# Projection blocks of a hybrid encoder layer: sixteen passes with the weights' high part, then eight with the low part, and a semaphore between

## Chip, cores and metric

The kernel runs on one core of one Trainium2 chip. The metric is the device time of one execution in microseconds (us), the median of several runs. Engines are named as in the profile: PE is the matrix engine (PEld its weight loads), DVE the vector engine, ACT the scalar engine, POOL the GpSimd engine, SP the sync engine, which here only issues DMAs.

## What is computed

One layer of an encoder over 1024 frames of width 1024, in float32. The part that matters here is the first product and what feeds on it:

```python
h = rmsnorm(x, pre_mix_g[l])
proj = h @ w_in[l]                      # (1024, 1024) @ (1024, 3216)
sb_in, rw_in, gla_in = split_sizes(proj, (3 * SB_WIDTH, RW_IN_WIDTH, GLA_IN_WIDTH))
o_sb = head_rmsnorm(stick_breaking_attention(...), sb_norm_g[l], SB_HEADS)
o_rw = rwkv7_time_mix(rw_in, ...)       # token shift, then a delta-rule state over the frames
o_gla = gla_linear_attention(...)
mixed = concatenate([o_sb, o_rw, o_gla]) @ w_out[l]
x = x + rmsnorm(mixed, post_mix_g[l])
x = x + rmsnorm(square(relu(rmsnorm(x, pre_ffn_g[l]) @ w_ff1[l])) @ w_ff2[l], post_ffn_g[l])
```

## The kernel before, in words

The program has three stages: `front` (the projection, and the RWKV-7 recurrence between its blocks, about the first 524 us of the span), `heads` (attention and GLA) and `back` (output projection and feed-forward). The change touches only `front`.

**The projection.** Float32 products are made of three passes in a faster format. Each operand is cut into a high part (the value rounded to that format) and a low part (the rest): `hH` and `hL` for the normalised input, `wH` and `wL` for the weights. A pass is one matmul of a 128 x 128 weight tile with 512 columns of the input. The 3216 weight columns are taken as 26 blocks of 128 (the last has 16), for each of the two halves of 512 frames: 52 blocks, numbered n = 0 to 51 (`BLOCKS`). Blocks 0 to 9 of a half are the RWKV columns (`NRW` is 10), 10 to 25 the others. A block has eight contraction steps k, each with the three passes `wL x hH`, `wH x hL`, `wH x hH` (L1232 to L1236), 24 passes that add up in one PSUM bank `F[n % 2]`. All buffers of a block (`raw`, `wH`, `wL`, `F`, `stage`) are double, chosen by b = n % 2.

**How a block's weights come.** `load_block` (L311) loads `raw[b]`, 512 KB, on SP's queue for blocks 0 to 12 and on ACT's for the rest; it waits until `wL` of block n - 2 has been made (`w_low`), since that reads `raw`. `wH` is a rounding copy of `raw`: by ACT for blocks 0 to 9 (`weight_high`, L517), by POOL for the others (L473). `wL` is the difference of `raw` and `wH`, by POOL, in four instructions of 128 x 256 (L477 to L479). Both copies wait for the semaphore `mul`, which block n - 2's last pass raises (L1239), since those passes read the two buffers. PE waits at the start of a block for `w_low` (L1226) and for the bank (`taken`, L1228). Block 0 and block 26 also wait for `hlow` ahead of each k (L1234), since the input's low part is made meanwhile.

**How a block leaves.** ACT takes the bank into `stage` (`take_block`, L224; for the RWKV columns DVE then adds the token shift, `shift_block`, L791), and `store_block` (L324) writes it to DRAM. ACT works in its written order: for blocks 10 on, `serve` (L248) takes block n, then issues the load of block n + 3, then the store of block n - 1, before it goes on to ACT's part of the recurrence.

**The order of the work.** `projection_steps` (L1205) is a generator; a `yield` ends a step of three passes, eight steps to a block. PE places the first ten blocks in one go (L1529). After that the table `FILL` says how many steps stand at each named point of the recurrence's own matmuls. The frames are worked in four units of 256; before unit 0 stand the points p1 to p6: `low_rank` and `norms` (L1269, inside block 11), then blocks 12 to 15 and one step of block 16, then `bonuses` (L1278), which waits for `rk_product` on DVE (L921). ACT's `inverse_norms(0)` (L591 to L598) stands behind its service of block 12, and DVE's chain of L890 to L925 waits for it.

Of the kernel before, what the change touches and what calls it, by code (L numbers as in the profile page):

```python
# [15 lines left out]
KB = D // P  # L16
# [111 lines left out]
def front(nc, con, args, proj, mixed, levels_d, early_pair, left):  # L128
# [25 lines left out]
    HALF_BLOCKS = NRW + NO  # L154
# [35 lines left out]
    with ExitStack() as st:  # L190
        r = Region(nc, st, "fr")
        hH, hL = r.sb("hH", [P, KB, HALF], F32R), r.sb("hL", [P, KB, HALF], F32R)
        wH = [r.sb(f"wH{s}", [P, KB, P], F32R) for s in range(2)]
        wL = [r.sb(f"wL{s}", [P, KB, P], F32R) for s in range(2)]
        raw = [r.sb(f"raw{s}", [P, KB, P]) for s in range(2)]
# [46 lines left out]
        F = [r.bank(f"F{n}") for n in range(2)]  # L242
# [6 lines left out]
        def s(name):  # L249
            if name in left:  # L250
                return left[name][0]
            if name not in sems:
                sems[name] = r.sem(name)
            return sems[name]
# [44 lines left out]
        def turn_bank(half, g):  # L299

            return K[g % 4] if half == 0 else F[g % 2]
# [133 lines left out]
        def _(pool):  # L435
# [31 lines left out]
            def split(n):  # L467
                b = n % 2
                wd = BLOCKS[n][2]
                if n >= NRW:  # L470
                    pool.wait_ge(s(f"raw_in{b}"), 16 * (n // 2 + 1))
                    pool.wait_ge(s(f"mul{b}"), n // 2)
                    pool.tensor_copy(wH[b][:, :, 0:wd], raw[b][:, :, 0:wd]).then_inc(s(f"w_high{b}"), 1)  # L473
                elif n >= 2:
                    pool.wait_ge(s(f"mul{b}"), n // 2)
                pool.wait_ge(s(f"w_high{b}"), n // 2 + 1)
                for k in range(0, KB, 2):  # L477

                    m = pool.tensor_tensor(wL[b][:, k:k + 2, 0:wd], raw[b][:, k:k + 2, 0:wd],  # L479
                                           wH[b][:, k:k + 2, 0:wd].bitcast(F32), ALU.subtract)  # L480
                m.then_inc(s(f"w_low{b}"), 1)

            split(0)
            split(1)
            pool.memset(state[:, :, 0, :], 0.0)
# [10 lines left out]
        def _(act):  # L496
# [22 lines left out]
            def weight_high(n):  # L519
                b = n % 2  # L520
                act.wait_ge(s(f"raw_in{b}"), 16 * (n // 2 + 1))
                if n >= 2:
                    act.wait_ge(s(f"mul{b}"), n // 2)
                act.copy(wH[b][:], raw[b][:]).then_inc(s(f"w_high{b}"), 1)  # L524

            def take_block(n):
# [673 lines left out]
        def _(pe):  # L1200
# [4 lines left out]
            def projection_steps():  # L1205

                for n in range(NBL):
                    half, at, wd, mu = BLOCKS[n]
                    b = n % 2
                    if n % HALF_BLOCKS == 0:  # L1210
                        pe.wait_ge(s("scaled"), (half + 1) * XH)
                        for g in range(KB):
# [8 lines left out]
                            for q in range(XH):  # L1221
                                m = pe.transpose(turn_bank(half, g)[:, q * P:(q + 1) * P], xt[:, q, g * P:(g + 1) * P],
                                                 ident[:])
                            m.then_inc(s("turned"), 1)
                            yield
                    pe.wait_ge(s(f"w_low{b}"), n // 2 + 1)  # L1226
                    if n >= 2:
                        pe.wait_ge(s(f"taken{b}"), n // 2)  # L1228
                    if half and n < HALF_BLOCKS + 2:

                        pe.wait_ge(s("hlow"), KB + KB - 1 + b)
                    for k in range(KB):  # L1232
                        if n % HALF_BLOCKS == 0:
                            pe.wait_ge(s("hlow"), half * KB + k + 1)  # L1234
                        for q, (w, a) in enumerate(((wL, hH), (wH, hL), (wH, hH))):
                            m = pe.matmul(F[b][0:wd, :], w[b][:, k, 0:wd], a[:, k, :],  # L1236
                                          start=(k == 0 and q == 0), stop=(k == KB - 1 and q == 2))
                        if k == KB - 1:
                            m.then_inc(s(f"mul{b}"), 1)  # L1239
                        yield  # L1240

            steps = projection_steps()

# [1783 lines left out]
```

## Time and profile before

| | |
|---|---|
| time, median of 3 runs | 1546.61 us (1545.81 to 1550.59) |
| the profiled execution: its time | 1547.76 us |
| its span | 1546.0 us |
| mean granted clock of PE, share of full speed | 0.979 |
| busy share PE, PEld | 94%, 74% |
| busy share DVE, ACT, POOL | 44%, 34%, 20% |
| mean DMA traffic | 80 GB/s |

The span runs from the first to the last instruction that the profile shows; the execution's own time is 1.76 us longer. A busy share is an average over stages that differ. The matmuls of one line follow one another faster than one of them lasts, since they are pipelined, so PE's pace is read from the distance of starts, not from durations.

### The profile page before, as it was taken

Reading aid. Unit: us, or ns where it says so; the run is one execution under the profiler, and the core shown is the slowest. Engines: PE = TensorE matmul, PEld = TensorE weight load, DVE = VectorE, ACT = ScalarE, POOL = GpSimd, SP = SyncE. Lnnn points to the kernel's source line nnn. Section 1 sums busy time; section 2 is a strip of 40 time slices with the busy share of each in tenths; the row PEclk is TensorE's granted clock in tenths of the full one; section 3 lists DMA queues with packets and bytes.
Section 4 is the critical chain, followed back from the end, with each engine's and each line's share of the span. In section 5 each row is a group of like instructions: output and inputs, shape, how many; then the busy total and the mean of one; then the engine's idle time right before and its main releaser. Section 6 shows DMA issues by size and latency. Waiting matters only on the chain.

```text
span 1546.0 us, 27828 instructions
## 1 busy us (share of the span) xinstructions
PE 1454.7 (94%) x11404; PEld 1143.6 (74%) x11404; DVE 680.5 (44%) x1101; ACT 531.9 (34%) x1037; POOL 308.0 (20%) x423
## 2 busy tenths in 40 slices
PE   7989989989899899998999999999999999999997
PEld 6767767767677665554777788888888888888876
DVE  6244252565652375756464424242333424242347
ACT  5422231433323387877343303031220303021132
POOL 6664514432332142525001000000000000000000
PEclk9999989999999799999999999999999999999999
DMA  6445413422225331122432302021120302011014
GB/s 198 142 130 139 116 43 96 126 72 78 59 72 126 120 70 41 44 71 67 164 123 95 110 1 95 14 68 41 41 68 0 106 2 85 24 63 45 27 63 168
DMA packets 144429, 124.15 MB, mean 80 GB/s; under 512 B 31437, under 2 KB 122762, under 8 KB 144330
## 3 DMA queue, kind: packets, MB, share of 16 engines
q1 hardware_dynamic: 98044, 92.90, 19.7%
q10 hardware_dynamic: 46286, 29.84, 6.9%
q8 instruction: 73, 1.20, 0.3%
q14 instruction: 26, 0.21, 0.0%
HBM read 97.88 MB, written 24.84 MB: 79 GB/s over the span
## 4 chain that ended last, share of the span: by engine, by line
PE 47%; DVE 2%; ACT 1%; DMA 1%; issue 1%; POOLq 0%; SPq 0%; DVEq 0%; ACTq 0%
PE all_ps_b L2047 22%; PE all_ps_b L2024 22%; PE all_ps_b L1614 2%; DMA bk_acc<-in_w_out 1%; POOLq L1634 0%; DVE bk_acc L1901 0%; PE all_ps_b L2017 0%; ACT bk_acc L1802 0%; DVE bk_acc L1911 0%; DVE bk_w1L L1872 0%; DVE bk_acc L1897 0%; DVE all_hL L1917 0%; DVE bk_w2L L1881 0%; DVE all_gL L1943 0%; ACT bk_rect L1833 0%
## 5 line engine op out<-in xcount | busy, mean ns | idle before, releaser
L1953 DVE TENSOR_TENSOR bk_acc<-bk_acc,all_ps_b 128x512 f32<-128x512 f32 x128 | 87.9, 686 | 274.5 <-PE all_ps_b L2047 274.4
L2024 PE MATMUL all_ps_b<-all_hH,bk_w1L 128*128 128x512 f32 x512 | 200.1, 391 | 5.1 <-PE all_ps_b L2047 2.2
L2047 PE MATMUL all_ps_b<-bk_w2H,all_gL 128*128 128x512 f32 x512 | 199.3, 389 | 2.5 <-DVE all_gL L1943 2.5
L2024 PE MATMUL all_ps_b<-all_hH,bk_w1H 128*128 128x512 f32 x512 | 199.3, 389 | 0.0
L2024 PE MATMUL all_ps_b<-all_hL,bk_w1H 128*128 128x512 f32 x512 | 199.3, 389 | 0.0
L2047 PE MATMUL all_ps_b<-bk_w2L,all_gH 128*128 128x512 f32 x512 | 199.2, 389 | 0.0
L2047 PE MATMUL all_ps_b<-bk_w2H,all_gH 128*128 128x512 f32 x512 | 199.2, 389 | 0.0
L1236 PE MATMUL fr_ps_F<-fr_hH,fr_wL 128*128 128x512 f32 (+1 forms) x416 | 176.2, 423 | 8.0 <-POOL fr_wL L479 8.0
L479 POOL TENSOR_TENSOR fr_wL<-fr_raw,fr_wH 128x256 fp32r<-128x256 f32 (+1 forms) x208 | 162.5, 813 | 26.8 <-ACT fr_wH L524 23.5
L1236 PE MATMUL fr_ps_F<-fr_hL,fr_wH 128*128 128x512 f32 (+1 forms) x416 | 165.8, 399 | 0.0
L1236 PE MATMUL fr_ps_F<-fr_hH,fr_wH 128*128 128x512 f32 (+1 forms) x416 | 165.2, 397 | 0.0
L1781 ACT CAST bk_w2H<-all_raw 128x1024 fp32r<-128x1024 f32 x32 | 32.8, 1046 | 356.1 <-PEq L2052 351.7
L2024 PEld LDWEIGHTS all_ps_b<-all_hH,bk_w1L 128*128 128x128 f32 x512 | 96.1, 188 | 28.2 <-issue 6.8
L2047 PEld LDWEIGHTS all_ps_b<-bk_w2H,all_gL 128*128 128x128 f32 x512 | 96.1, 188 | 22.9 <-DVE all_gL L1943 2.9
L2024 PEld LDWEIGHTS all_ps_b<-all_hH,bk_w1H 128*128 128x128 f32 x512 | 96.1, 188 | 20.1
L2047 PEld LDWEIGHTS all_ps_b<-bk_w2L,all_gH 128*128 128x128 f32 x512 | 96.1, 188 | 19.9
L2047 PEld LDWEIGHTS all_ps_b<-bk_w2H,all_gH 128*128 128x128 f32 x512 | 96.1, 188 | 19.9
L2024 PEld LDWEIGHTS all_ps_b<-all_hL,bk_w1H 128*128 128x128 f32 x512 | 96.1, 188 | 19.6
L1236 PEld LDWEIGHTS fr_ps_F<-fr_hH,fr_wL 128*128 128x128 f32 (+1 forms) x416 | 78.4, 189 | 34.5 <-POOL fr_wL L479 10.9
L473 POOL CAST fr_wH<-fr_raw 128x1024 fp32r<-128x1024 f32 (+1 forms) x42 | 45.8, 1090 | 257.3 <-PE fr_ps_F L1236 246.6
L1236 PEld LDWEIGHTS fr_ps_F<-fr_hH,fr_wH 128*128 128x128 f32 (+1 forms) x416 | 78.5, 189 | 19.6 <-issue 0.3
L1941 DVE CAST all_gH<-bk_rect 128x512 fp32r<-128x512 f32 x64 | 27.3, 426 | 145.8 <-ACT bk_rect L1833 145.8
(353 smaller groups left out, 2295.0 us busy)
## 6 DMA issues: line engine op xcount, KB each, us to landing
fr_raw<-in_w_in ACTq DMA_DIRECT2D x37, 512.0 KB, 4.1
bk_raw<-in_w_ff SPq DMA_DIRECT2D x32, 512.0 KB, 4.5
all_raw<-in_w_ff SPq DMA_DIRECT2D x32, 512.0 KB, 4.7
projected<-fr_stage ACTq DMA_DIRECT2D x39, 256.0 KB, 4.4
fr_raw<-in_w_in SPq DMA_DIRECT2D x13, 512.0 KB, 4.2
fr_xt<-in_x SPq DMA_DIRECT2D x8, 512.0 KB, 5.0
bk_acc<-in_x SPq DMA_DIRECT2D x8, 512.0 KB, 3.4
x_after_mixers<-bk_acc SPq DMA_DIRECT2D x8, 512.0 KB, 2.6
```

Source lines behind the costliest of these rows:

```text
L473: pool.tensor_copy(wH[b][:, :, 0:wd], raw[b][:, :, 0:wd]).then_inc(s(f"w_high{b}"), 1)
L479: m = pool.tensor_tensor(wL[b][:, k:k + 2, 0:wd], raw[b][:, k:k + 2, 0:wd], wH[b][:, k:k + 2, 0:wd].bitcast(F32), ALU.subtract)
L1236: m = pe.matmul(F[b][0:wd, :], w[b][:, k, 0:wd], a[:, k, :], start=(k == 0 and q == 0), stop=(k == KB - 1 and q == 2))
L1614: i = pe.matmul(bank[:], m[:, k, ts], w[:, k, :], start=(k == first and q == 0), stop=(k == last and q == 2), skip_group_check=True)
L1781: act.copy(w2H[:, i, :], raw2[i % 2][:]).then_inc(w2_high, 1)
L1941: dve.tensor_copy(gH[:, i, hs], g32).then_inc(g_high, 1)
L1953: dve.tensor_tensor(acc[:, j, ds], acc[:, j, ds], ybank[g % 4][:], ALU.add).then_inc(collected, 1)
L2024: m = pe.matmul(bank[s][h][:], w[s][:, k, :], a[:, k, hs], start=(k == 0 and q == 0), stop=(k == KB - 1 and q == 2))
L2047: m = pe.matmul(ybank[g % 4][:], a[:, i, ts], w[:, i, ds], start=(i == 0 and q == 0), stop=(i == FB - 1 and q == 2))
```

## The change

A block now first multiplies `wH` with `hL` and `hH` for all eight k, sixteen passes, and then `wL` with `hH`, eight passes. PE waits for `w_high` at the block's start and for `w_low` ahead of the seventeenth pass. The sixteenth pass raises a new semaphore `hi_used`, and the copies into `wH` (on ACT and on POOL) wait for that of block n - 2 instead of `mul`; the subtraction into `wL` still waits for `mul`. Blocks 0 and 26 keep the three passes of each k together, now with `wL x hH` last. The yields stand after every third pass as before, so that a step has the same size.

```diff
@@ -469,11 +469,11 @@
                 wd = BLOCKS[n][2]
                 if n >= NRW:
                     pool.wait_ge(s(f"raw_in{b}"), 16 * (n // 2 + 1))
+                    pool.wait_ge(s(f"hi_used{b}"), n // 2)
+                    pool.tensor_copy(wH[b][:, :, 0:wd], raw[b][:, :, 0:wd]).then_inc(s(f"w_high{b}"), 1)
+                pool.wait_ge(s(f"w_high{b}"), n // 2 + 1)
+                if n >= 2:
                     pool.wait_ge(s(f"mul{b}"), n // 2)
-                    pool.tensor_copy(wH[b][:, :, 0:wd], raw[b][:, :, 0:wd]).then_inc(s(f"w_high{b}"), 1)
-                elif n >= 2:
-                    pool.wait_ge(s(f"mul{b}"), n // 2)
-                pool.wait_ge(s(f"w_high{b}"), n // 2 + 1)
                 for k in range(0, KB, 2):
 
                     m = pool.tensor_tensor(wL[b][:, k:k + 2, 0:wd], raw[b][:, k:k + 2, 0:wd],
@@ -520,7 +520,7 @@
                 b = n % 2
                 act.wait_ge(s(f"raw_in{b}"), 16 * (n // 2 + 1))
                 if n >= 2:
-                    act.wait_ge(s(f"mul{b}"), n // 2)
+                    act.wait_ge(s(f"hi_used{b}"), n // 2)
                 act.copy(wH[b][:], raw[b][:]).then_inc(s(f"w_high{b}"), 1)
 
             def take_block(n):
@@ -1223,21 +1223,30 @@
                                                  ident[:])
                             m.then_inc(s("turned"), 1)
                             yield
-                    pe.wait_ge(s(f"w_low{b}"), n // 2 + 1)
+                    pe.wait_ge(s(f"w_high{b}"), n // 2 + 1)
                     if n >= 2:
                         pe.wait_ge(s(f"taken{b}"), n // 2)
                     if half and n < HALF_BLOCKS + 2:
 
                         pe.wait_ge(s("hlow"), KB + KB - 1 + b)
-                    for k in range(KB):
-                        if n % HALF_BLOCKS == 0:
+                    if n % HALF_BLOCKS == 0:
+                        passes = [(k, q) for k in range(KB) for q in range(3)]
+                    else:
+                        passes = [(k, q) for k in range(KB) for q in range(2)] + [(k, 2) for k in range(KB)]
+                    for at_, (k, q) in enumerate(passes):
+                        if n % HALF_BLOCKS == 0 and q == 0:
                             pe.wait_ge(s("hlow"), half * KB + k + 1)
-                        for q, (w, a) in enumerate(((wL, hH), (wH, hL), (wH, hH))):
-                            m = pe.matmul(F[b][0:wd, :], w[b][:, k, 0:wd], a[:, k, :],
-                                          start=(k == 0 and q == 0), stop=(k == KB - 1 and q == 2))
-                        if k == KB - 1:
+                        if q == 2 and k == 0:
+                            pe.wait_ge(s(f"w_low{b}"), n // 2 + 1)
+                        w, a = ((wH, hL), (wH, hH), (wL, hH))[q]
+                        m = pe.matmul(F[b][0:wd, :], w[b][:, k, 0:wd], a[:, k, :],
+                                      start=(at_ == 0), stop=(at_ == len(passes) - 1))
+                        if (k, q) == (KB - 1, 1):
+                            m.then_inc(s(f"hi_used{b}"), 1)
+                        if (k, q) == (KB - 1, 2):
                             m.then_inc(s(f"mul{b}"), 1)
-                        yield
+                        if at_ % 3 == 2:
+                            yield
 
             steps = projection_steps()
```

On PE, at the end of block 11 and the start of block 12, right after the two matmuls of `norms` (the number behind F, wH and wL is the buffer, even blocks 0, odd blocks 1). Before:

```order
L1236 MATMUL fr_ps_F1<-fr_hL,fr_wH1 128x512
L1236 MATMUL fr_ps_F1<-fr_hH,fr_wH1 128x512
L1236 MATMUL fr_ps_F0<-fr_hH,fr_wL0 128x512 [waits fr_taken0,fr_w_low0]
L1236 MATMUL fr_ps_F0<-fr_hL,fr_wH0 128x512
L1236 MATMUL fr_ps_F0<-fr_hH,fr_wH0 128x512
```

and now, from the fifteenth pass of block 12 to the second of block 13:

```order
L1242 MATMUL fr_ps_F0<-fr_hL,fr_wH0 128x512
L1242 MATMUL fr_ps_F0<-fr_hH,fr_wH0 128x512
L1242 MATMUL fr_ps_F0<-fr_hH,fr_wL0 128x512 [waits fr_w_low0]
L1242 MATMUL fr_ps_F0<-fr_hH,fr_wL0 128x512 x7
L1242 MATMUL fr_ps_F1<-fr_hL,fr_wH1 128x512 [waits fr_taken1,fr_w_high1]
L1242 MATMUL fr_ps_F1<-fr_hH,fr_wH1 128x512
```

The wait for the low part has moved from the first pass of a block to the seventeenth; the first waits for the high part.

On POOL, the splitting of two blocks from block 10 on, before:

```order
L473 CAST fr_wH0<-fr_raw0 128x1024 [waits fr_mul0,fr_raw_in0]
L479 TENSOR_TENSOR fr_wL0<-fr_raw0,fr_wH0 128x256 [waits fr_w_high0]
L479 TENSOR_TENSOR fr_wL0<-fr_raw0,fr_wH0 128x256 x3
L473 CAST fr_wH1<-fr_raw1 128x1024 [waits fr_mul1,fr_raw_in1]
L479 TENSOR_TENSOR fr_wL1<-fr_raw1,fr_wH1 128x256 [waits fr_w_high1]
```

and now:

```order
L473 CAST fr_wH0<-fr_raw0 128x1024 [waits fr_hi_used0,fr_raw_in0]
L479 TENSOR_TENSOR fr_wL0<-fr_raw0,fr_wH0 128x256 [waits fr_mul0,fr_w_high0]
L479 TENSOR_TENSOR fr_wL0<-fr_raw0,fr_wH0 128x256 x3
L473 CAST fr_wH1<-fr_raw1 128x1024 [waits fr_hi_used1,fr_raw_in1]
L479 TENSOR_TENSOR fr_wL1<-fr_raw1,fr_wH1 128x256 [waits fr_mul1,fr_w_high1]
```

The instructions keep their places; the wait for `mul` has gone from the copy to the first subtraction.

## Rows read from the trace of the kernel before

**Rows 1.** The page's first part: busy time, share of span and instructions of each engine

```profile
PE 1454.7 (94%) x11404; PEld 1143.6 (74%) x11404; DVE 680.5 (44%) x1101; ACT 531.9 (34%) x1037; POOL 308.0 (20%) x423
```

**Rows 2.** Waits of PE, 0 to 540 us: us in total, times, longest us

```profile
PE fr_ps_F L1236 <- POOL fr_wL L479: 8.0, 5, 3.9
...
PE fr_ps_F L1222 <- DVE fr_hL L785: 5.5, 2, 2.9
```

**Rows 3.** Timeline of PE: start, us, engine, line, operation, tiles [idle before <-releaser]

```profile
17.80 0.48 PE L1236 MATMUL fr_ps_F<-fr_hH,fr_wL 128*128 128x512 f32 x1
...
23.34 0.39 PE L1236 MATMUL fr_ps_F<-fr_hH,fr_wL 128*128 128x512 f32 x1
...
28.55 0.39 PE L1236 MATMUL fr_ps_F<-fr_hH,fr_wH 128*128 128x512 f32 x1
...
73.59 0.39 PE L1236 MATMUL fr_ps_F<-fr_hH,fr_wH 128*128 128x512 f32 x1
...
89.31 0.39 PE L1236 MATMUL fr_ps_F<-fr_hH,fr_wH 128*128 128x512 f32 x1
...
93.62 0.79 PE L1236 MATMUL fr_ps_F<-fr_hH,fr_wL 128*128 128x512 f32 x1 [3.92 <-POOL fr_wL L479]
...
101.23 0.39 PE L1236 MATMUL fr_ps_F<-fr_hH,fr_wH 128*128 128x512 f32 x1
...
114.68 0.50 PE L1236 MATMUL fr_ps_F<-fr_hH,fr_wL 128*128 128x512 f32 x1 [2.18 <-POOL fr_wL L479]
...
121.67 0.39 PE L1236 MATMUL fr_ps_F<-fr_hH,fr_wH 128*128 128x512 f32 x1
...
122.58 1.46 PE L1285 MATMUL fr_ps_S<-fr_sa,fr_same_r 128*128 128x256 f32 x6
...
172.21 0.50 PE L1236 MATMUL fr_ps_F<-fr_hH,fr_wL 128*128 128x512 f32 x1 [1.37 <-POOL fr_wL L479]
172.54 0.39 PE L1236 MATMUL fr_ps_F<-fr_hL,fr_wH 128*128 128x512 f32 x1
```

**Rows 4.** Windows, PE: stretch, us, busy (x), granted clock, DMA share, GB/s

```profile
93.60:98.00 4.40, 4.38 (x10) 0.50 0.65 179
...
115.80:119.20 3.40, 3.40 (x10) 0.53 0.85 229
```

**Rows 5.** Timeline of POOL, the splitting of blocks 12 to 15 and of block 22

```profile
87.91 5.66 POOL L479 TENSOR_TENSOR fr_wL<-fr_raw,fr_wH 128x256 fp32r<-128x256 f32 x4
...
94.63 2.80 POOL L479 TENSOR_TENSOR fr_wL<-fr_raw,fr_wH 128x256 fp32r<-128x256 f32 x4
...
101.76 1.04 POOL L473 CAST fr_wH<-fr_raw 128x1024 fp32r<-128x1024 f32 x1 [4.34 <-PE fr_ps_F L1236]
102.88 3.55 POOL L479 TENSOR_TENSOR fr_wL<-fr_raw,fr_wH 128x256 fp32r<-128x256 f32 x4
...
107.20 1.81 POOL L473 CAST fr_wH<-fr_raw 128x1024 fp32r<-128x1024 f32 x1 [0.77 <-PE fr_ps_F L1236]
...
109.09 5.54 POOL L479 TENSOR_TENSOR fr_wL<-fr_raw,fr_wH 128x256 fp32r<-128x256 f32 x4
...
166.66 5.49 POOL L479 TENSOR_TENSOR fr_wL<-fr_raw,fr_wH 128x256 fp32r<-128x256 f32 x4
```

**Rows 6.** Timeline of ACT and its DMA queue, 93 to 103 us

```profile
93.60 0.40 ACTq L316 DMA_DIRECT2D fr_raw<-in_w_in  x1
...
101.67 0.38 ACTq L316 DMA_DIRECT2D fr_raw<-in_w_in  x1
...
102.72 0.85 ACT L596 ACTIVATE fr_bt<-fr_bt 128x768 f32<-128x768 f32 x1 [0.46 <-issue]
```

**Rows 7.** Timeline of DVE, first and eighth step of the first unit's chain

```profile
104.55 1.28 DVE L890 TENSOR_TENSOR fr_kk<-fr_kk,fr_bt 128x768 f32<-128x768 f32 x1 [11.56 <-ACT fr_bt L598]
...
113.97 1.47 DVE L921 TENSOR_TENSOR fr_sa<-fr_rs,fr_sw 128x768 f32<-128x768 f32 x1
```

**Rows 8.** DMA issues, 86 to 120 us: count, KB each, median us to landing

```profile
fr_raw<-in_w_in ACTq DMA_DIRECT2D x4, 512.0 KB, 4.2
```

## The prediction, made before the changed kernel was run

> **What bounds the kernel now.** I read the page first: PE is busy 94% of the span, twice any other engine but its own weight loads [rows 1]. So what can be won is time in which PE stands, or runs slow. Next, PE's waits in the front: it stands 8.0 us, five times, for POOL's low part `wL` [rows 2]. The reader should see that this is the only wait that the change can touch. The timeline of PE then shows where: 3.92 us ahead of block 12, 2.18 ahead of block 15, 1.37 ahead of block 22, and by subtraction 0.53 in two small waits among the first ten blocks; none lies behind 173 us [rows 3]. The idle time is not the whole price. The granted clock was 0.50 of full speed just after the first of these waits and 0.53 a moment after the second, that is the lower of its two levels, 1.2 instead of 2.4 GHz [rows 4].
>
> **The pace.** In block 1 nothing waits: its first pass starts at 23.34, its last at 28.55 [rows 3], so a pass takes 5.21 / 23 = 0.2265 us, sixteen 3.62, eight 1.81, a block 5.44. After a wait the second pass comes 0.33 behind the first instead of 0.23 (172.21, 172.54) [rows 3]: a restart costs 0.1.
>
> **Term 1, blocks 0 to 9: 1.5 us.** Block 1 starts at 23.34, and 215 passes later, at 72.04, the last pass of block 9 would start if nothing waited; it started at 73.59 [rows 3]. The loss is 1.55. In the new order PE needs only `wH` at a block's start, which is made before the four subtractions (2.80 us undisturbed [rows 5]), and the low part 3.62 later. Both waits and restarts go; lowest 0, highest 1.55, and I take 1.5. The earlier copy itself is worth nothing here: ACT's copy for block n + 2 stands behind its taking of block n, which waits for `mul` anyway.
>
> **Term 2, block 12: 5.9 us.** Before: from the last pass of block 11 (89.31) to the first of 12 (93.62) it is 4.08 more than the pace; block 12 takes 7.61 instead of 5.21 from first to last pass, since ten passes ran at the lower clock [rows 3, 4]. Loss 6.48. POOL's subtractions lasted 5.66 instead of 2.80 and ended at 93.57 [rows 5]. After: all comes 1.5 earlier (SP loads block 12 behind the stores of the first ten blocks, so POOL's part moves too), so block 12 starts at 88.04, its seventeenth pass is due at 91.66, and the low part is there at 92.07. What is left is 0.46 and a restart, 0.57. The clock stays up after so short a wait: PE restarted at full pace after 1.37 idle at 172.21 [rows 3]. Recovered 5.9; lowest 3.5 if the slow passes stay, highest 6.48.
>
> **Term 3, block 15: 3.5 us.** Before: 2.18 idle is 2.34 over the pace, and 6.99 instead of 5.21 within the block is 1.78 [rows 3], loss 4.12. Whether it goes depends on a queue of waits, so I walk it. PE would start block 13 at 94.0, 14 at 99.5, 15 at 104.9 and 16 at 110.35, with seventeenth passes of 14 and 15 at 103.1 and 108.5.
> - ACT's load of block 14 waits for the low part of 12, as before (issued at 93.60 [rows 6]): 92.1, landed 4.2 later [rows 8], 96.3.
> - POOL's low part of 13 ends 3.86 behind that of 12, as before (97.43 against 93.57 [rows 5]): 95.93. PE needs it at 97.7.
> - **The wait that is added behind ACT:** it services block 12 at 94.2 already, but then its load of block 15 waits for the low part of 13, until 95.95, and all behind it on ACT waits too. The first step of `inverse_norms` follows 1.05 later (101.67 to 102.72 [rows 6]): 97.0; DVE's chain starts 1.83 later (104.55) and reaches the end of `rk_product` after 10.89 [rows 7]: 109.75.
> - POOL copies block 14 from 96.3 to 97.3 (1.04) and subtracts in about 3.7, most of it beside DVE's chain as before (3.55) [rows 5]: 101.1, two us before PE needs it. Block 15's copy and subtractions stood wholly beside that chain, 1.81 and 5.54 [rows 5]: 102.9 and 108.5, just when PE asks. Block 16's copy: 110.4, just when PE asks.
> - `bonuses` would stand at 111.0 instead of 122.58 [rows 3]; DVE is done 1.3 before.
>
> Two steps have nothing to spare, so I take 3.5 of the 4.12; lowest 0.2, if the load lands 1 us later, PE stands 1.8 in the middle of block 15 and the clock falls as before.
>
> **Term 4, block 22: 1.6 us.** 1.37 idle is 1.53 over the pace, and a restart [rows 3]. POOL's subtractions ended at 172.15, 5.49 long [rows 5]. PE now needs the copy alone, which may start 1.81 earlier, sixteen passes into block 20; the low part is asked for 3.62 later. Lowest 1.4, highest 1.64.
>
> **What is added: 0.** Each block has one more wait and one more signal on PE. Block 0 already has a wait ahead of each k and a signal at its end, and its 24 passes with the start of the next block take 5.54 instead of 5.44 (17.80 to 23.34 [rows 3]): at most 0.1 for seven waits, so at most 0.7 for 52. I take nothing. The Trainium skill, "TensorE: Matmul & The Clock Gate", section "The cost: per-tile semaphore tail", speaks against this: increments by matmuls are written one after another, 26.3 ns each. By that rule the 52 new ones would cost an estimated 1.4 us and the time would be 1535.5; the signal at the end of block 0 shows no such step within the 0.1.
>
> Behind 173 us nothing is recovered, and nothing later: every wait that was replaced is on an event that comes no later than the old one. What PE gains in the first half it keeps, as all later work follows PE's own order.
>
> **Sum.** 1.5 + 5.9 + 3.5 + 1.6 = 12.5 us. The profiled execution took 1547.76, which would become 1535.3; the median of the runs shown is 1546.61, 1.15 below, so I forecast 1534.1.
>
> **Rivals.**
> - **Block 15 stays stalled.** Term 3 falls to its lowest, 0.2; the sum is 9.2, the time 1537.4. For it: two steps of the walk without a margin. Chance 0.10.
> - **Half of it is given back at the change of halves**, where PE waits 5.5 us for DVE's `hL` [rows 2]. Were that wait to double, because DVE has its own chain there, the sum would be 7.0, the time 1539.6. Against it: `hL` is made from PE's own transposes, so it moves with PE. Chance 0.06.
> - **POOL makes no progress beside DVE.** The low part of 14 would have 1.4 of its 2.80 us done when DVE's chain starts at 98.85 and would end 1.4 behind it, at 111.15. PE would stand 8.1 ahead of the seventeenth pass of block 14; `bonuses` come at 119.2, 3.4 earlier than before; with term 4 5.0, less 2.4 for a slow restart as in block 12: 2.6, the time 1544.0. Against it: the 5.54 us of POOL lie inside DVE's chain, so it does progress at half speed [rows 5, 7]. Chance 0.07. The Trainium skill, "SBUF — State Buffer", section "Who interferes with whom", has the strict form: a DVE instruction with two SBUF inputs and a reading GpSimd instruction exclude each other, and the loser blocks fully. By that rule taken over the chain the time would be this rival's; the rows show it instruction by instruction at most.
> - **The wait in the middle drains PE in every block (slower).** If a wait, even one already met, keeps the next pass from starting before the last has ended, a block loses 0.39 - 0.23 = 0.17, 0.05 from POOL's end to PE's start (93.57 to 93.62), and the restart 0.11: 0.33, times 52, 17.2 [rows 3, 5]. The time is 1551.3, above no change by 0.3%; it decides against the forecast from 0.24 a block. Against it: block 0's seven waits. Chance 0.03.
> - That the new semaphore does nothing is nearly my forecast: of the four terms only the fourth uses it. The gain is in starting on the high part.
>
> **How the numbers follow.** A measurement of this kernel can tell about 0.3%, 4.6 us, from no change. The forecast has 0.74. Faster: the forecast and the first two rivals, 0.90; the same: the third, 0.07; slower: the fourth, 0.03. The range: all losses recovered is 1.55 + 6.48 + 4.12 + 1.64 = 13.8, 1532.8, and 1.3 for the spread below the median (0.8) and restarts not counted; above, the second rival's 1539.6 and 0.8 for the spread: 1531.5 to 1540.4. It leaves out the last two rivals.
>
> **What would show it.** PE's wait for the low part falls from 8.0 to under 1 us and stands at the seventeenth pass. `bonuses` starts near 111, with the granted clock at full in blocks 12 to 15. ACT's load of block 15 is issued at about 96, a us and a half after it took block 12. From there to the end of the front all starts keep a lead of 11 to 13 us. I am wrong if PE stands over 1 us in block 14 or 15 (third term), if the lead shrinks behind 190 us (second rival), or if the seventeenth pass of a block that does not wait starts more than 0.25 behind the sixteenth (fourth).

## The result: 13.7 us less, nearly all of it in blocks 0 to 22

| | before | after |
|---|---|---|
| median of 5 runs each, us | 1546.61 (1545.34 to 1550.59) | 1532.87 (1531.25 to 1533.18) |
| ratio, 95% interval | | 0.9902 (0.9883 to 0.9921) |
| profiled execution: its time, span | 1547.76, 1546.0 | 1533.18, 1531.5 |
| mean granted clock of PE | 0.979 | 0.983 |

The forecast was 1534.1, the range 1531.5 to 1540.4. The median lies inside; the ratio, taken on 1546.61, gives 1531.45, just below the low edge. The sum of the terms was 12.5; the medians differ by 13.7, and by the ratio it is 15.2.

The page's first part for the changed kernel, against [rows 1]:

```profile
PE 1447.8 (95%) x11404; PEld 1141.0 (75%) x11404; DVE 677.6 (44%) x1101; ACT 532.6 (35%) x1037; POOL 310.1 (20%) x423
```

As many matmuls take 6.9 us less busy time, 5.3 of it ahead of `bonuses` and 1.5 from there to `heads`: passes at the lower clock have gone, not only idle time. The waits of PE from 0 to 540 us (us in total, times, longest), against [rows 2]:

```profile
...
PE fr_ps_S L1328 <- ACT fr_out L641: 5.9, 3, 2.7
PE fr_ps_F L1222 <- DVE fr_hL L785: 5.4, 2, 2.9
PE fr_ps_K L1380 <- ACT fr_s L659: 5.1, 5, 1.3
```

There is no row for `wL`, where 8.0 us stood: PE waits for the low part nowhere, in the middle of a block or at its start. The wait for `hL` is what it was. PE's timeline shows the last eight passes of a block as one row, since nothing comes between them (start, us, engine, line, operation, tiles). Blocks 12 to 15, and then `bonuses`, against 122.58 in [rows 3]:

```profile
92.86 1.98 PE L1242 MATMUL fr_ps_F<-fr_hH,fr_wL 128*128 128x512 f32 x8
...
98.30 1.98 PE L1242 MATMUL fr_ps_F<-fr_hH,fr_wL 128*128 128x512 f32 x8
...
103.74 1.98 PE L1242 MATMUL fr_ps_F<-fr_hH,fr_wL 128*128 128x512 f32 x8
...
109.18 1.98 PE L1242 MATMUL fr_ps_F<-fr_hH,fr_wL 128*128 128x512 f32 x8
...
111.68 1.46 PE L1294 MATMUL fr_ps_S<-fr_sa,fr_same_r 128*128 128x256 f32 x6
```

The four blocks from 12 on follow each other every 5.44 us, the pace of block 1 in the kernel before. Over the whole stretch the granted clock is full (window 88 to 112: us, then busy time and instructions of PE, PEld, DVE, ACT and POOL, granted clock, DMA share, GB/s):

```profile
88.00:112.00 24.00, 24.00 (x108) 19.86 (x107) 16.93 (x12) 6.26 (x9) 23.68 (x21) 1.00 0.45 123
```

PE is busy for all 24.00 us of it, and so, nearly, is POOL: 23.68.

**Where the time went.** The start of PE's first pass varies between executions (17.80 before, 18.98 after) as PE's first loads land earlier or later, so the starts below are counted from it. `low_rank` is the first work behind the ten first blocks; the transposes of the second half stand behind block 22; `heads` is the next stage.

| us behind the first pass | before | after | lead |
|---|---|---|---|
| `low_rank` | 56.11 | 54.62 | 1.49 |
| `bonuses` of the first unit | 104.78 | 92.70 | 12.08 |
| first transposes of the second half | 177.36 | 163.62 | 13.74 |
| start of `heads` | 508.00 | 491.71 | 16.29 |
| end of the span | 1528.2 | 1512.52 | 15.7 |

The lead grows by 1.49 (first term), 10.59 (second and third) and 1.66 (fourth): 13.74, against 13.8 for all losses together. The other 2.55 us arise between the transposes and `heads`. The span gained 14.5: 13.74 and 2.55, less 1.18 for the later first pass and 0.6 in the later stages. One place in that stretch is where PE ran at a higher clock in this execution; PE's windows there in both (us, busy (x), granted clock, DMA share, GB/s), first the kernel before,

```profile
402.00:410.00 8.00, 7.77 (x109) 0.57 0.18 60
```

and the changed one:

```profile
389.00:397.00 8.00, 8.00 (x158) 0.79 0.26 88
```

Whether the change has a part in the 2.55 was left to the repeats below. The prediction had the lead staying at 11 to 13 us to the end of the front; it grows to 16.3.

### The profile page after: what moved, and what is told of

Read it like the earlier page. It is cut to its first block, busy times and chain, and to the rows that moved or that the text cites. A ratio compares the mean times of both kernels' runs of the same rounds, so it can differ in the third digit from the quotient of the medians.

```text
span 1531.5 us, 27870 instructions
## 1 busy us (share of the span) xinstructions
PE 1447.8 (95%) x11404; PEld 1141.0 (75%) x11404; DVE 677.6 (44%) x1101; ACT 532.6 (35%) x1037; POOL 310.1 (20%) x423
## 4 chain that ended last, share of the span: by engine, by line
PE 47%; DVE 2%; ACT 1%; DMA 1%; issue 1%; POOLq 0%; DVEq 0%; ACTq 0%
PE all_ps_b L2056 23%; PE all_ps_b L2033 22%; PE all_ps_b L1623 2%; DMA bk_acc<-in_w_out 1%; POOLq L1643 0%; DVE bk_acc L1910 0%; PE all_ps_b L2026 0%; ACT bk_acc L1811 0%; DVE bk_acc L1920 0%; DVE bk_w1L L1881 0%; DVE bk_acc L1906 0%; DVE all_hL L1926 0%; DVE all_gL L1952 0%; ACT bk_rect L1842 0%; DVE bk_acc L1983 0%
## 5 line engine op out<-in xcount | busy, mean ns | idle before, releaser
L1242 PE MATMUL fr_ps_F<-fr_hH,fr_wL 128*128 128x512 f32 (+1 forms) x416 | 112.6, 400 | 0.0
L1242 PEld LDWEIGHTS fr_ps_F<-fr_hL,fr_wH 128*128 128x128 f32 (+1 forms) x416 | 77.4, 186 | 19.5 <-issue 1.1
```

What stands on the lines that cost most here:

```text
L1242: m = pe.matmul(F[b][0:wd, :], w[b][:, k, 0:wd], a[:, k, :], start=(at_ == 0), stop=(at_ == len(passes) - 1))
```

## The experiments

The theory: the gain comes from asking for the low part 3.62 us later, which is enough for all four losses to go. Its rivals: the gain comes from freeing the high buffer earlier; the added waits and signals cost something that is covered by a larger gain; part of the gain, or of the 2.55, belongs to the second half.

**Starting on the high part alone.** The semaphore is taken out, the copies wait for the whole block again:

```diff
-                    pool.wait_ge(s(f"hi_used{b}"), n // 2)
+                    pool.wait_ge(s(f"mul{b}"), n // 2)
...
-                    act.wait_ge(s(f"hi_used{b}"), n // 2)
+                    act.wait_ge(s(f"mul{b}"), n // 2)
...
-                        if (k, q) == (KB - 1, 1):
-                            m.then_inc(s(f"hi_used{b}"), 1)
```

> The new order of passes and the wait for the high part alone at a block's start stay; the semaphore hi_used is taken out, and the copies into the high buffer wait for mul again. Theory (the gain is in starting on the high part): from PE's first projection pass to the matmuls named bonuses 92.7 us as in the changed kernel (before: 104.8), no wait of PE for POOL's low part over 0.3 us, a time within 2 us of the changed kernel's 1532.9. Rival (the gain is in freeing the high buffer early): the waits ahead of blocks 12, 15 and 22 return, 102 to 105 us from first pass to bonuses, a time of 1543 to 1547.

Measured: 1534.79 us (1533.4 to 1537.64), ratio 0.9937 (0.9918 to 0.9956). `bonuses` start 92.69 us behind the first pass (changed kernel 92.70), the transposes 163.67 (163.62), and PE waits for `wL` nowhere. So the whole lead of 13.7 us at the transposes comes from the order of the passes, in block 22 too. The time alone would not show this: the ratio is 0.0035 above the changed kernel's, with intervals that just meet, and behind the transposes the semaphore does something (see "The second half" below). POOL's timeline of this run shows why the semaphore isn't needed there (start, us, engine, line, operation [idle before <-releaser]):

```profile
153.61 1.04 POOL L473 CAST fr_wH<-fr_raw 128x1024 fp32r<-128x1024 f32 x1 [2.90 <-PE fr_ps_F L1242]
154.73 5.51 POOL L479 TENSOR_TENSOR fr_wL<-fr_raw,fr_wH 128x256 fp32r<-128x256 f32 x4
```

and PE's seventeenth pass of that block:

```profile
162.38 1.98 PE L1242 MATMUL fr_ps_F<-fr_hH,fr_wL 128*128 128x512 f32 x8
```

The copy still waits for PE, and the subtractions are as long as before (5.49, [rows 5]); but they end at 160.24 and PE asks 2.1 us later.

**Freeing the high buffer early alone.** PE takes the passes in the new order and raises `hi_used`, but waits for the low part at the block's start, as before the change:

```diff
-                    pe.wait_ge(s(f"w_high{b}"), n // 2 + 1)
+                    pe.wait_ge(s(f"w_low{b}"), n // 2 + 1)
...
-                        if q == 2 and k == 0:
-                            pe.wait_ge(s(f"w_low{b}"), n // 2 + 1)
```

> The new order of passes and hi_used stay, but PE waits for the low part already at a block's start. Theory: block 12 is held by its load and by slow subtractions, not by its buffer, so its wait of 3.9 us and its slow passes return whole; the copy for block 15 can come at most 0.8 us earlier and that for block 22 about 1.1; 103 to 105 us from first pass to bonuses, PE waits 6 to 8 us for POOL's low part, a time of 1543 to 1547. Rival: 92 to 95 us and 1533 to 1535.

Measured: 1537.4 us (1534.95 to 1540.59), ratio 0.9946 (0.9928 to 0.9963); `bonuses` at 100.28, the transposes at 171.18, `low_rank` at 56.65. The expectation was missed: there is a lead of 6.2 us at the transposes against the profile of before, 5.1 against its repeat below (176.23), though nothing in the first ten blocks. The waits of PE at blocks 12 and 15:

```profile
92.56 0.50 PE L1240 MATMUL fr_ps_F<-fr_hL,fr_wH 128*128 128x512 f32 x1 [2.29 <-POOL fr_wL L479]
...
111.39 0.50 PE L1240 MATMUL fr_ps_F<-fr_hL,fr_wH 128*128 128x512 f32 x1 [0.58 <-POOL fr_wL L479]
```

and the clock behind each of them (PE's windows, as above):

```profile
92.60:96.60 4.00, 4.00 (x13) 0.68 0.68 186
111.40:117.20 5.80, 5.74 (x24) 1.00 0.50 136
```

At block 15 the wait is 0.58 us instead of 2.18, and the clock no longer falls behind it. Among the first ten blocks a wait of 1.36 us stands, and one of 0.17 ahead of block 16. POOL's timeline, the copy of block 12 and the splitting of blocks 14 and 15:

```profile
86.42 1.04 POOL L473 CAST fr_wH<-fr_raw 128x1024 fp32r<-128x1024 f32 x1 [6.63 <-DMA fr_raw<-in_w_in]
...
98.22 1.04 POOL L473 CAST fr_wH<-fr_raw 128x1024 fp32r<-128x1024 f32 x1 [1.13 <-PE fr_ps_F L1240]
...
100.09 2.83 POOL L479 TENSOR_TENSOR fr_wL<-fr_raw,fr_wH 128x256 fp32r<-128x256 f32 x4 [0.83 <-PE fr_ps_F L1240]
...
105.79 5.55 POOL L479 TENSOR_TENSOR fr_wL<-fr_raw,fr_wH 128x256 fp32r<-128x256 f32 x4
```

The copy of block 14 starts while block 12's last eight passes still run, so its subtractions take 2.83 us instead of 3.55 [rows 5], and block 15's begin 3.3 us earlier than before, though PE itself is only 1.7 ahead there. Block 22's wait is gone too. By the starts of the blocks, the 6.2 us are 2.2 at block 12, 2.9 at block 15 and 1.6 at block 22, less 0.5 lost in the first ten. Block 12's part is not the early copy's: its copy was released by the load, not by PE, and against the repeat of before that part is 1.1. So the early copy would be worth some 4.5 us by itself, at blocks 15 and 22; at these blocks it is worth nothing beside the new order, since the same waits have then gone already. The parts do not add up: up to the transposes, 13.7 and 4.5 give 13.7.

**Many waits and signals.** In the 50 blocks other than 0 and 26, seven more waits, all met long before, and seven more signals, to a semaphore that nobody reads:

```diff
+                        if q == 0 and k and n % HALF_BLOCKS:
+                            pe.wait_ge(s(f"w_high{b}"), n // 2 + 1)
...
+                        if q == 1 and k < KB - 1 and n % HALF_BLOCKS:
+                            m.then_inc(s("counted"), 1)
```

> The changed kernel with seven more waits (already met) and seven more semaphore signals in each of 50 blocks, 350 of each. Theory (a met wait and a signal cost PE nothing that shows): sixteen passes with the high part still take 3.6 us, a time within 2 us of the changed kernel's 1532.9. Rival (each met wait drains PE, 0.33 us): about 115 us more, 1648. By the skill's rule of 26.3 ns for each signal an estimated 9 us more, 1542.

> The kernel with 350 more waits and 350 more signals a second time, beside the changed kernel in the same job. Theory (they cost nothing, and its first time of 1531.3 was chance of the clock): within 2 us of the changed kernel. Rival (more frequent waits make it faster): 2 us or more below the changed kernel again.

Measured: 1531.3 us (1527.44 to 1533.86), ratio 0.9917 (0.9899 to 0.9935), and again 1534.59 (1529.34 to 1535.95), 0.9913 (0.989 to 0.9936); `bonuses` at 92.69 and 92.68, the transposes at 163.65 and 163.60. The rival of a faster kernel fell with the second run, 0.8 us below the changed kernel beside it. 350 waits and 350 signals cost nothing that the trace resolves. A drain of the engine at a met wait would have cost 350 x 0.33 = 115 us.

**Asking earlier.** The first experiment again, but with the low part asked for after eight passes of a block instead of sixteen, 1.8 us earlier (`mul` is raised by the block's last pass):

```diff
-                        passes = [(k, q) for k in range(KB) for q in range(2)] + [(k, 2) for k in range(KB)]
+                        passes = [(k, q) for k in range(KB // 2) for q in range(2)] + [(k, 2) for k in range(KB)]
+                        passes += [(k, q) for k in range(KB // 2, KB) for q in range(2)]
```

> As the run without hi_used, but the eight passes with the low part come after eight passes with the high part (contraction steps 0 to 3), the other eight after them: PE asks for the low part 1.8 us after a block's start instead of 3.6. Theory (what decides is how late the low part is asked for; in the changed kernel it was there 1.1 us ahead of need in block 12 and 0.8 ahead in block 15): PE now waits about 0.7 us in block 12 and 0.3 to 1.0 in block 15, 93.5 to 94.8 us from first pass to bonuses, a time 1 to 3 us above the run without hi_used. Rival (any start ahead of the low part is enough): 92.7 us and no wait.

Measured: 1534.21 us (1531.43 to 1540.05), ratio 0.9924 (0.9907 to 0.9942); `bonuses` at 93.78, 1.08 later than in the changed kernel. PE's timeline has a wait at each of the two blocks that the prediction had called tight, 12 and 15, and at no other:

```profile
91.29 0.96 PE L1243 MATMUL fr_ps_F<-fr_hH,fr_wL 128*128 128x512 f32 x3 [0.25 <-POOL fr_wL L479]
...
108.15 1.20 PE L1243 MATMUL fr_ps_F<-fr_hH,fr_wL 128*128 128x512 f32 x4 [0.25 <-POOL fr_wL L479]
```

So it matters how late the low part is asked for. The waits are shorter than expected (0.25 us each; by the starts of the blocks behind them they cost 0.53 and 0.55), and the time is not above that of the first experiment but 0.6 us below, within the scatter.

**Both kernels again,** with nothing changed: the kernel before once, the changed one twice (the second time beside the gate's second run).

> The kernel before once more, unedited, as a measure of what differs without any edit. Theory: 104.8 us from first pass to bonuses and 177.4 to the first transposes of the second half, each within 1 us; from there to the end of the front 327 to 333 us, as in the runs with the new order; ratio 0.998 to 1.002. Rival (the old order is slower in the second half too): 330.6 us again.

> The changed kernel once more, unedited. Theory (12.1 us are won before the matmuls named bonuses and 1.7 at block 22; the further 2.3 us that the changed kernel was ahead at the end of the front are a shorter stretch at the lower clock, which differs from execution to execution): 92.7 us from first pass to bonuses, 163.7 to the first transposes of the second half, but from there to the end of the front anything between 327 and 333 us; ratio 0.989 to 0.993. Rival (the change itself speeds the second half): 328 us again from there to the end of the front, as in the first profile of the changed kernel (before: 331).

> The changed kernel once more, for the comparison with the gate put later: second half 327 to 331 us, bonuses of the first unit 92.7 us and first transposes of the second half 163.6 us after the first pass, ratio to the kernel before 0.990 to 0.992.

Measured: before 1547.4 us (1539.95 to 1551.99), ratio 1.0004 (0.9987 to 1.0021); changed 1535.38 (1529.48 to 1538.05), 0.992 (0.9897 to 0.9944), and 1533.78 (1528.53 to 1534.44), 0.9902 (0.9885 to 0.9919).

*The second half.* From the transposes to `heads` the first profiles took 330.64 and 328.09 us. The repeats took 328.72 (before), 328.61 and 325.93 (changed). The first of the changed two is what its expectation gave to the rival, the last lies below the 327 to 331 expected. The stretch varies from one execution to the next, with the clock that it is granted, and the stages from `heads` on vary as well, from 1017.0 to 1024.2. But the semaphore has a part in it. Of the eleven profiles with the same second half (the first four experiments and the one with the store first, below, among them), the four without `hi_used`, which are both of the kernel before, the first experiment and "Asking earlier", take 328.7 to 331.3 us, and the seven with it 325.9 to 328.7. Three of PE's waits show the difference without the clock. Before (us in total, times, longest):

```profile
PE fr_ps_K L1328 <- DVE fr_rb L1041: 3.1, 3, 1.8
...
PE fr_ps_S L1506 <- DVE fr_state L1008: 1.7, 1, 1.7
...
PE fr_ps_K L1328 <- DVE fr_ak L1041: 0.2, 1, 0.2
```

in the first experiment:

```profile
PE fr_ps_K L1335 <- DVE fr_rb L1041: 3.1, 3, 1.8
...
PE fr_ps_S L1513 <- DVE fr_state L1008: 1.7, 1, 1.7
...
PE fr_ps_K L1335 <- DVE fr_ak L1041: 0.2, 1, 0.2
```

and in the changed kernel:

```profile
PE fr_ps_K L1337 <- DVE fr_rb L1041: 2.5, 2, 1.3
...
PE fr_ps_S L1515 <- DVE fr_state L1008: 1.5, 1, 1.5
```

The four profiles without the semaphore all have the larger figures for `fr_rb` and `fr_state`, and the nine with it, the gate's two among them, all have the smaller ones. So about 1.0 of the 2.55 us is the semaphore's. That POOL's copy, which comes earlier, lies against other steps of DVE fits: ahead of the longest of these waits the copy starts 7.6 us before PE's matmul in a repeat of the changed kernel and 5.1 in the first experiment, and DVE's steps from L932 to the one that PE waits for take 12.24 us instead of 12.65. That this is the cause is argued, not tested. The other 1.5 us are within the scatter.

The scatter reaches the first half too: against the repeat of before, the changed kernel's lead at the transposes is 12.62 us instead of 13.74.

*The margins.* The last repeat missed its expectation in the first half: `bonuses` at 93.60, not 92.7. Its POOL timeline, block 12, and the copies of blocks 13 and 15,

```profile
85.96 1.04 POOL L473 CAST fr_wH<-fr_raw 128x1024 fp32r<-128x1024 f32 x1 [7.95 <-DMA fr_raw<-in_w_in]
87.08 5.71 POOL L479 TENSOR_TENSOR fr_wL<-fr_raw,fr_wH 128x256 fp32r<-128x256 f32 x4
92.74 1.03 POOL L473 CAST fr_wH<-fr_raw 128x1024 fp32r<-128x1024 f32 x1
...
102.20 1.73 POOL L473 CAST fr_wH<-fr_raw 128x1024 fp32r<-128x1024 f32 x1 [0.98 <-DMA fr_raw<-in_w_in]
```

and the seventeenth passes of blocks 12 to 15 on PE:

```profile
92.84 2.11 PE L1242 MATMUL fr_ps_F<-fr_hH,fr_wL 128*128 128x512 f32 x8 [0.16 <-POOL fr_wL L479]
...
98.42 1.98 PE L1242 MATMUL fr_ps_F<-fr_hH,fr_wL 128*128 128x512 f32 x8
...
103.86 1.98 PE L1242 MATMUL fr_ps_F<-fr_hH,fr_wL 128*128 128x512 f32 x8
...
109.63 2.12 PE L1242 MATMUL fr_ps_F<-fr_hH,fr_wL 128*128 128x512 f32 x8 [0.17 <-POOL fr_wL L479]
```

The first pass of this run began at 18.66. Block 12's load landed so that the copy starts 67.30 us behind it (66.66 in the first profile of the changed kernel), and the subtractions took 5.71 us instead of 5.00: the low part comes 1.36 us later, and PE waits at blocks 12 and 15. From the seventeenth pass of block 14 to that of 15 it is 5.77 instead of 5.44, and 0.13 more goes at the restart: 0.46 us for each of the two waits, which makes the 0.91 by which `bonuses` are late. The clock stayed at full behind both.

The repeat of before shows the same scatter from the other side: its wait at block 12 was 3.43 us instead of 3.92, and `bonuses` came 1.12 us earlier than in the first profile, a little outside the expectation.

**The store first.** ACT's timeline of the changed kernel shows another releaser than the prediction names. `serve` of block 11 issues the load of block 14 (which waits for the low part of 12) and behind it block 10's store, and ACT can take block 12 into the same `stage` buffer only when that has landed:

```profile
91.78 0.40 ACTq L316 DMA_DIRECT2D fr_raw<-in_w_in  x1
92.22 0.59 ACTq L330 DMA_DIRECT2D projected<-fr_stage  x1
96.55 0.60 ACT L537 ACTIVATE fr_stage<-fr_ps_F 128x512 f32<-128x512 f32 x1 [6.52 <-DMA projected<-fr_stage]
96.58 0.37 ACTq L316 DMA_DIRECT2D fr_raw<-in_w_in  x1
96.99 0.59 ACTq L330 DMA_DIRECT2D projected<-fr_stage  x1
97.63 0.85 ACT L596 ACTIVATE fr_bt<-fr_bt 128x768 f32<-128x768 f32 x1 [0.48 <-issue]
```

In the third execution, above, the taking came 79.29 us behind the first pass (here 77.57), released by the same store, and it was block 15's load, issued behind it, for which POOL's copy then waited. So the two issues were exchanged:

```diff
-                        if n + 3 < NBL:
-                            load_block(act, n + 3)
                         if n > NRW and n != HALF_BLOCKS + NRW:
                             store_block(act, n - 1)
+                        if n + 3 < NBL:
+                            load_block(act, n + 3)
```

> The changed kernel, in which ACT issues the store of block n - 1 ahead of the load of block n + 3. Theory: what holds ACT's taking of block 12 (77.6 us behind the first pass in the first profile of the changed kernel, 79.3 in its third) is the landing of block 10's store, which stands in ACT's order behind the load of block 14 and its wait for the low part of 12. Then the store goes out some 3 us earlier, ACT takes block 12 at 75.7 to 76, released by PE and not by a DMA, and its load of block 15 then waits for the low part of 13, to 77.2 to 77.8. bonuses stay at 92.7, the first transposes of the second half at 163.6, and the time within 2 us of the changed kernel's. Rival, the prediction's walk as it stands: ACT is held by the low part of 13 alone; then the taking of block 12 stays at 77.5 or later.

Measured: 1530.88 us (1530.06 to 1534.74), ratio 0.9905 (0.988 to 0.993); first pass at 19.11, `bonuses` at 92.70 behind it, the transposes at 163.63. ACT's timeline:

```profile
91.70 0.39 ACTq L316 DMA_DIRECT2D fr_raw<-in_w_in  x1
95.01 0.60 ACT L537 ACTIVATE fr_stage<-fr_ps_F 128x512 f32<-128x512 f32 x1 [4.84 <-PE fr_ps_F L1242]
95.01 0.34 ACTq L330 DMA_DIRECT2D projected<-fr_stage  x1
96.31 0.39 ACTq L316 DMA_DIRECT2D fr_raw<-in_w_in  x1
96.75 0.85 ACT L596 ACTIVATE fr_bt<-fr_bt 128x768 f32<-128x768 f32 x1 [1.14 <-POOL fr_wL L479]
```

The taking is released by PE, at 75.90, and only now the low part of 13 is what holds the load, as the prediction had it. It gains nothing: `inverse_norms` starts 1.0 us earlier (77.64 instead of 78.65), so does DVE's chain, and more of block 14's subtractions lies beside it:

```profile
97.35 4.27 POOL L479 TENSOR_TENSOR fr_wL<-fr_raw,fr_wH 128x256 fp32r<-128x256 f32 x4
...
103.41 5.57 POOL L479 TENSOR_TENSOR fr_wL<-fr_raw,fr_wH 128x256 fp32r<-128x256 f32 x4
```

They take 4.27 us instead of 3.58, and the low part of 15 is ready at 108.98, 0.33 us ahead of its seventeenth pass (109.31).

**The gate, later.** The largest wait of PE left in the front behind its first loads is that for `fr_out` (5.9 us above), in the function `gate`, which PE runs between two products of the recurrence. Here it stands one product later:

```diff
                 crossed("r32", slot("s3"), slot("s0"), ("z32", "rt16"), False)
+                crossed("rt32", slot("R"), None, ("r32",), True)
...
                     gate(i - 1)
-                crossed("rt32", slot("R"), None, ("r32",), True)
```

> The changed kernel with one more edit: PE's gate matmuls of the unit before, for which it waits 5.9 us in three places for ACT's affine step, come behind the 48 small matmuls of rt32 instead of ahead of them. Expected: the three waits fall by about 1 us each, to 2 to 4 us in all, and the stretch from the first transposes of the second half to the end of the front by 2 to 4 us; time 1529 to 1532. Rival (ACT's copy of rt32 stands behind its affine step, so PE waits for that copy instead): no change.

> The changed kernel with each gate put behind the crossed product of the next unit, a second time, beside the changed kernel on the same chip. If the 4.6 us by which its second half was shorter in the first run are the edit's, the second half (first transposes of the second half to start of heads) is 322 to 325 us, the waits of the gate sum to 3 to 4.5 us, and the ratio to the kernel before lies 0.002 to 0.004 under that of the changed kernel. If they were scatter of the clock, the second half is 327 to 331 us and the two ratios differ by less than 0.001.

Measured: 1530.12 us (1528.12 to 1535.77), ratio 0.9904 (0.9882 to 0.9925), and again 1530.09 (1528.54 to 1532.11), 0.9888 (0.9872 to 0.9904). The row of the wait, in both runs (the first shown):

```profile
PE fr_ps_S L1328 <- ACT fr_out L641: 3.7, 3, 1.7
```

In the three profiles of the changed kernel it is 5.9, 6.3 and 6.1. The second half takes 323.45 and 322.78 us, below all eleven others (325.9 to 331.3). In the two comparisons on one chip the ratio lies 0.0016 and 0.0014 under the changed kernel's, some 2.3 us, less than the second expectation had it. Part of the shorter second half is the clock: in the window 204 to 384 us PE's granted clock is 1.00 in both runs of the gate, and 0.99 in the repeat of the changed kernel beside the first of them (0.93 there from 320 to 345). The shorter wait is shown, and a shorter second half with it; why the clock stays up there was not followed. The gain in time has the same sign twice, but the intervals overlap each time, so its size stays open. Its two medians are the lowest seen here.

## Where the prediction held, and which steps of it failed

**What bounds the kernel: right, but not all of it.** The wait for the low part and the slow passes behind it were nearly the whole of what the change moved, and nothing took their place: no new wait of PE, no later arrival of anything behind 173 us. Two steps of the sum failed, both too low: the 1.2 us that the walk left standing at blocks 12 and 15 (terms 2 and 3), and "Behind 173 us nothing is recovered", where about 1.0 us came back.

**Term 1 (1.5): right.** Measured 1.49.

**Terms 2 and 3 (5.9 and 3.5): the mechanism right, two allowances not used.** Together 10.59 came back, not 9.4. The step that failed here is what the prediction left standing: 0.57 us at block 12, where the low part was to be 0.4 late, and 0.62 at block 15. The walk against the profile after, with that profile's starts set 1.18 back for its later first pass:

| step | walked | found |
|---|---|---|
| low part of 12 ready | 92.07 | 90.57 |
| seventeenth pass of 12 | 91.66 | 91.68 |
| ACT's load of 15 | 95.95 | 95.40 |
| `rk_product` ends | 109.75 | 109.73 |
| low part of 15 ready | 108.5 | 107.20 |
| seventeenth pass of 15 | 108.5 | 108.00 |
| `bonuses` | 111.0 | 110.50 |

Of the 1.5 us at the first step, 0.8 are an earlier copy (block 12's load had landed sooner) and 0.66 shorter subtractions; 5.00 us stand here where 5.66 had been [rows 5]:

```profile
85.64 1.04 POOL L473 CAST fr_wH<-fr_raw 128x1024 fp32r<-128x1024 f32 x1 [7.13 <-DMA fr_raw<-in_w_in]
86.75 5.00 POOL L479 TENSOR_TENSOR fr_wL<-fr_raw,fr_wH 128x256 fp32r<-128x256 f32 x4
```

All behind it in the queue of waits came earlier by what was left of that. The margins at blocks 12 and 15 were then 92.86 - 91.75 = 1.1 and 109.18 - 108.38 = 0.8 us. The walk took one execution's landing time as the landing time. That it can come out as walked is shown by the third execution of the changed kernel, where the low part of 12 is ready 74.13 us behind the first pass (walked: 92.07 - 17.80 = 74.27) and 0.91 us are lost, against the 1.19 of the prediction; of the nine profiles that start on the high part and ask for the low part after sixteen passes it is the one that waits. When the low part is asked for 1.8 us earlier, both blocks wait in the kernel without the semaphore, too.

**The wait behind ACT: the time nearly right, the cause wrong.** The walk has ACT take block 12 at 94.2 and then wait for the low part of 13, to 95.95. ACT's load of block 15 was issued at 95.40 in those terms. But "it services block 12 at 94.2 already" failed: the taking itself came only at 95.37, held by block 10's store, and the low part of 13 was there at 95.20 (93.55 + 2.83 - 1.18). Two waits fell on the same quarter of a microsecond. The walk left the store out of its queue. `inverse_norms` follows the load by 1.05 us, as before.

**Term 4 (1.6): the size right, the reason wrong.** Measured 1.66, from `bonuses` to the transposes. "Of the four terms only the fourth uses it", the prediction says of the semaphore. The first experiment has no semaphore and recovers the term as well. The loss there was 1.5 us, and asking 3.62 later covers it without help. The prediction named both effects, and should have asked of each what it is worth alone.

**Behind 173 us (0): wrong.** The reason given, that every new wait is on an event that comes no later than the old one, shows that nothing is lost there. It does not show that nothing is won. PE's waits for `fr_rb`, `fr_state` and `fr_ak` fell from 5.0 to 4.0 us, and only in the runs with `hi_used`: the one place where the semaphore paid is one for which the prediction has no term.

**Added waits and signals (0): right.** 350 of each show no price. The Trainium skill, "TensorE: Matmul & The Clock Gate", section "The cost: per-tile semaphore tail", gives 26.3 ns for each increment, for the matmuls of tiles packed into the array together; by that figure 350 would be an estimated 9.2 us, and no run here shows any of it in this stream of 512-column passes.

**The rivals.** Block 15 did not stay stalled. The change of halves gave nothing back: the wait for `hL` is 5.4 us (before 5.5). The drain in the middle of a block fell with the third experiment. That POOL stands still beside DVE fell with the profile after: block 15's four subtractions took 5.57 us, wholly inside DVE's chain (99.46 to 110.91), and ended before it:

```profile
99.46 0.96 DVE L890 TENSOR_TENSOR fr_kk<-fr_kk,fr_bt 128x768 f32<-128x768 f32 x1 [6.90 <-ACT fr_bt L598]
...
109.12 1.79 DVE L921 TENSOR_TENSOR fr_sa<-fr_rs,fr_sw 128x768 f32<-128x768 f32 x1
```

POOL advances at half the pace that it has alone (2.8 us). The Trainium skill, "SBUF — State Buffer", section "Who interferes with whom", says that the loser blocks fully, for the whole instruction. Taken over the chain, as the rival takes it, these rows speak against it; for single instructions they do not decide.

**The range.** All losses recovered gave 1532.8, and the median is 1532.87. That they meet so closely is luck: the losses were read from one profile of before, whose repeat loses 1.1 us less up to the transposes; 1.0 us came from where the sum has nothing; and the changed kernel's three ratios (0.9902, 0.992, 0.9902) stand for 12.4 to 15.2 us. The low edge added 1.3 us for spread, but single executions of the changed kernel lie between 1528.5 and 1538.1. The bound on blocks 0 to 22 held; the spread of the rest of the program was set too small. (The 0.74% that the prediction gives for its forecast is 0.81%: 12.5 of 1546.6.)

## What to carry to other kernels

Where a matmul sums products of several operands, take first those whose operand is made first, and ask for the one that is made last as late as the sum allows: here it cost nothing that shows and hid the making behind sixteen passes that do not need it. Two remedies for the same wait do not add up, so price each alone; and look for what an earlier release does elsewhere, since here the semaphore, worth nothing at the waits it was meant for, saved about 1.0 us at others. Give a step that meets its due time within a microsecond the spread of its DMA's landing, not one landing.

## What the runs showed that was not expected

**The clock behind a wait.** PE's granted clock fell to the lower of its two levels behind waits of 3.92, 3.43, 2.29 and 2.18 us (0.50 to 0.68 over the next 3.4 to 4.4 us), and stayed at 1.00 behind 1.37 us ahead of block 22, and behind 0.58, 0.17 and 0.16 in the experiments. The fall can come later than the wait: after 3.43 us, in the repeat of before, PE restarted at 93.39 at full pace and the first slow pass stands at 94.90. A wait of 3.92 us cost 6.48 in this way and one of 2.18 cost 4.12, so shortening the second to 0.58 gave back more than the idle time that went.

**POOL beside DVE.** Four subtractions take 2.8 us alone and 5.0 to 5.7 beside DVE's steps with two inputs, which in turn lengthen from 0.95 us to between 1.3 and 1.8. POOL has no slack in this stretch (23.68 of 24.00 us busy), so the time from block 12 to 15 now hangs on it by 0.8 to 1.1 us.
